# Block compression with the weight stationary and the cache streamed, three sequences at a time, and wider expert weight tiles

## The diff under test

The hidden layer of the compression swaps its operands: a 64x64 piece of `w1` is stationary, and the cache columns of up to three sequences (192, or 128 with two) are streamed. There are six groups, three of keys, then three of values, and two buffer sets of three sequences each. `w1` of one kind is held at a time, in both halves of the partitions, loaded in quarters; the quarters for the values are loaded as the last group of keys is done with them. The position rows are one more column of the first group of each kind. The hidden rows come out turned, so the transposes go. The diff also lays out the `gate` and `up` slots of the experts as 512 rows of 512 columns (2 KB a row), counted by a semaphore of their own.

```diff
-        w1d = take(2, HD, P)
-        posd = take(HD)
-        w2d = take(2, HD)
-        hid = take(2, P)
-        chd = take(2, P)
-        pz = take(2, P)
+        w1c = take(HD, P)
+        w2 = take(2, HD)
+        chid = take(16)
+        FREE = cursor[0]
+        chd = take(2, 3, NKV, NBLK)
...
-        pageA = take(2, NPG, KVC)
-        top_cmp = cursor[0]
-        pageB = ring[:, 0:4, :].rearrange("p (s u) (n x) -> p s (u n) x", s=2, n=8)
...
+        SEQ1 = NPG * KVC
+        SETS = (ARENA // 4 - 3 * SEQ1 - HD, 0)
...
+        GROUPS = [(0, 0, 3), (0, 3, 3), (0, 6, 2), (1, 0, 3), (1, 3, 3), (1, 6, 2)]
+        posn = [view(SETS[kvi] + 3 * SEQ1, HD, parts=64) for kvi in range(2)]
+        pw2w = view(SETS[0] + SEQ1, 4, KD, 256)
...
-        def cmp_page(eng, name, dst, n, pg):
-
-            src = a["cache_kv"][bass.ds(pg, 1), :, 0:2].rearrange("g l s k d -> (g l) s (k d)")
-            eng.dma_start(dst[:, :, n, :], src).then_inc(sem(name), 16)
+        def cmp_page(eng, name, i, j, n, pg):
+
+            src = a["cache_kv"][bass.ds(pg, 1), :, GROUPS[i][0]].rearrange("g l k d -> (g l) (k d)")
+            eng.dma_start(view(SETS[i % 2] + j * SEQ1 + n * KVC, KVC), src).then_inc(sem(name), 16)
+
+        def first_weight(eng, kvi, r, q):
+
+            src = a["cmp_w1"][kvi].rearrange("(l d) h -> l d h", d=HD)[:, 16 * q:16 * q + 16, :]
+            eng.dma_start(w1c[64 * r:64 * r + 64, 16 * q:16 * q + 16, :], src).then_inc(sem(f"w1_in{q}"), 16)
...
+            weights(2, RING)
+            for q in range(4):
+                first_weight(sp, 0, 1, q)
+            weights(RING, 8)
...
+            for i in range(1, len(GROUPS)):
+                kvi, b0, count = GROUPS[i]
+                for j in range(count):
+                    pages = [page((b0 + j) * NPG + n) for n in range(NPG)]
+                    if j == 0 and i == 1:
+                        sp.wait_ge(slot_used, 8)
+                    elif j == 0:
+                        sp.wait_ge(sem("cmp_used"), i - 1)
                     for n, pg in enumerate(pages):
-                        cmp_page(sp, name, dst, n, pg)
-
-            sp.wait_ge(sem("cmp_used"), NB - 1)
+                        cmp_page(sp, "cmp_inB" if i % 2 else "cmp_inA", i, j, n, pg)
...
                 if k < 22:
                     w = a["moe_w_up" if k % 2 else "moe_w_gate"][0]
-                    c0 = (k // 2) * 256
-                    src = w[e, :, c0:c0 + 256].rearrange("e (k p) n -> p (e k) n", p=P)
-                    dst = slot.rearrange("p (k n) -> p k n", k=KD)
+                    c0, cn, r0, kn = (512 * (k // 4), 512, 4 * P * (k % 4 // 2), 4) if k < 20 else (2560, 256, 0, KD)
+                    src = w[e, r0:r0 + kn * P, c0:c0 + cn].rearrange("e (k p) n -> p (e k) n", p=P)
+                    dst = slot.rearrange("p (k n) -> p k n", k=kn)
...
             def expert_slots(e, turn, k0=0):
                 for k in range(k0, 33):
                     last = k - MRING
-                    sp.wait_ge(slot_used, turn * EPAD + (M0 + (4 * (last // 4) + 4 if 0 <= last < 20 else last + 1)))
+                    if last < 0:
+                        sp.wait_ge(slot_used, turn * 11 + (M0 + k - 10))
+                    else:
+                        sp.wait_ge(sem("gu_mm"), turn * 11 + (2 * (last // 4) + 2 if last < 20 else 11))
                     expert_slot(e, turn, k)
...
-            gp.wait_ge(slot_used, START["pw1"] + 2)
-            pages = [page(n) for n in range(NPG)]
-            for n, pg in enumerate(pages):
-                cmp_page(gp, "cmp_in0", pageA, n, pg)
+            gp.wait_ge(sem("x_mm"), 1)
+            for j in range(GROUPS[0][2]):
+                pages = [page(j * NPG + n) for n in range(NPG)]
+                for n, pg in enumerate(pages):
+                    cmp_page(gp, "cmp_in0", 0, j, n, pg)
             gp.wait_ge(sem("pw1_ev"), 4)
...
                 sc.activation(acc[:, c, :], hT[:, c, :], ACT.Square).then_inc(sem("norm_sq"), 1)
+            for q in range(4):
+                first_weight(act, 0, 0, q)
+            for kvi in range(2):
+                act.dma_start(w2[:, kvi, :], a["cmp_w2"][kvi]).then_inc(sem("w2_in"), 16)
+            act.dma_start(posn[0], a["cmp_pos"][0]).then_inc(sem("w2_in"), 16)
...
+            def hidden_act(i):
+
+                kvi, b0, count = GROUPS[i]
+                act.wait_ge(sem("cmp_used"), i + 1)
+                bk = 2 * (i % 2)
+                if b0 == 0:
+                    c0 = NPG * NKV * count
+                    sc.activation(pbias[:, kvi:kvi + 1], ps[:, bk, c0:c0 + 1], ACT.Copy).then_inc(sem("pb_ready"), 1)
+                    act.wait_ge(sem("pb_ready"), kvi + 1)
+                for r in range(2):
+                    h = ps[:, bk + r, 0:NPG * NKV * count].rearrange("p (s n k) -> p s k n", s=count, k=NKV)
+                    dst = chd[:, i % 2, 0:count].rearrange("p s k (n r) -> p s k n r", r=2)[:, :, :, :, r]
+                    ins = sc.activation(dst, h, ACT.Silu, bias=pbias[:, kvi:kvi + 1])
                 ins.then_inc(sem("ch_ready"), 1)
...
+            def second_weight(q):
+
+                for r in range(2):
+                    first_weight(act, 1, r, q)
+
...
+            hidden_act(1)
+            for q in range(3):
+                act.wait_ge(sem("w1_used"), q + 1)
+                second_weight(q)
+                if q == 1:
+                    blocks_out(1)
+            act.wait_ge(sem("cmp_used"), 3)
+            second_weight(3)
+            hidden_act(2)
+            blocks_out(2)
+            hidden_act(3)
+            blocks_out(3)
+            hidden_act(4)
...
-            def hidden(b, d0, d1):
-
+
+            def hidden(i, d0, d1):
+
+                kvi, b0, count = GROUPS[i]
+                columns = NPG * NKV * count
+                bk = 2 * (i % 2)
                 if d0 == 0:
-                    name, before = ("cmp_in0", 0) if b == 0 else ("cmp_inB", b // 2) if b % 2 else ("cmp_inA", b // 2 - 1)
-                    pe.wait_ge(sem(name), (before + 1) * NPG * 16)
-                x = bufs[b % 2].rearrange("p s n (k d) -> p s (n k) d", k=NKV)
+                    if i == 0:
+                        pe.wait_ge(sem("cmp_in0"), 48 * 16)
+                    else:
+                        pe.wait_ge(sem("cmp_inB" if i % 2 else "cmp_inA"), (0, 48, 32, 96, 80, 128)[i] * 16)
+                    if b0 == 0:
+                        pe.wait_ge(sem("w2_in"), (3 + kvi) * 16)
+                    if i >= 2:
+                        pe.wait_ge(sem("ch_ready"), i - 1)
                 for d in range(d0, d1):
+                    if b0 == 0 and d % 16 == 0:
+                        pe.wait_ge(sem(f"w1_in{d // 16}"), 32 * (kvi + 1))
                     for r in range(2):
                         rows = slice(64 * r, 64 * r + 64)
-                        for kvi in range(2):
-                            ins = mm(ps[64 * kvi:64 * kvi + 64, 2 * (b % 2) + r, 0:P], x[rows, kvi, :, d],
-                                     w1d[rows, kvi, d, :], start=(d == 0), stop=(d == HD - 1), skip_group_check=True)
+                        n = columns + (1 if r == 0 and b0 == 0 else 0)
+                        x = base0[rows, SETS[i % 2]:SETS[i % 2] + n * HD].rearrange("p (c d) -> p c d", d=HD)[:, :, d]
+                        for half in range(2):
+                            out_rows = slice(64 * half, 64 * half + 64)
+                            ins = mm(ps[out_rows, bk + r, 0:n], w1c[rows, d, out_rows], x, start=(d == 0), stop=(d == HD - 1),
+                                     skip_group_check=True)
+                    if i == 2 and d % 16 == 15 and d < HD - 1:
+                        ins.then_inc(sem("w1_used"), 1)
                 if d1 == HD:
                     ins.then_inc(sem("cmp_used"), 1)
...
+            def project(i):
+
+                kvi, b0, count = GROUPS[i]
+                pe.wait_ge(sem("ch_ready"), i + 1)
+                if i == 0:
+                    pe.wait_ge(sem("pw1_scaled"), 8)
+                else:
+                    pe.wait_ge(sem("co_ev"), i)
+                for k in range(NKV):
+                    pr, q = divmod(k, 2)
+                    if kvi == 0:
+                        ins = mm(ps[64 * q:64 * q + 64, 4, pr * count * NBLK:(pr + 1) * count * NBLK], w2[:, 0, :],
+                                 chd[:, i % 2, 0:count, k, :], start=True, stop=True, skip_group_check=True)
+                    else:
+                        for j in range(count):
+                            ins = mm(ps[0:NBLK, 4 + j // 2, (j % 2) * KVC + k * HD:(j % 2) * KVC + (k + 1) * HD],
+                                     chd[:, i % 2, j, k, :], w2[:, 1, :], start=True, stop=True, skip_group_check=True)
                 ins.then_inc(sem("co_mm"), 1)
...
+            for i in range(1, 5):
+                hidden(i, 0, 32)
+                project(i - 1)
+                hidden(i, 32, HD)
+            hidden(5, 0, 8)
+            pe.wait_ge(sem("conv_done"), 1)
```

(164 more changed lines are left out.)

60 lines of the change are left out of this document (18 added, 42 removed).

## The computation

```python
def compress(rows, pos_emb, w1, w2):          # per sequence: 2048 rows, 4 heads of 64
    B, L, KVH, dh = rows.shape
    nc = L // BLOCK                           # BLOCK = 64, so 32 blocks per sequence
    blk = rows.reshape(B, nc, BLOCK, KVH, dh) + pos_emb[None, None, :, None, :]
    flat = jnp.transpose(blk, (0, 1, 3, 2, 4)).reshape(B, nc, KVH, BLOCK * dh)
    return jax.nn.silu(flat @ w1) @ w2        # w1: 4096 x 128, w2: 128 x 64
...
    kc = compress(full[:, :nc * BLOCK, 0], cmp_pos[0], cmp_w1[0], cmp_w2[0])
    vc = compress(full[:, :nc * BLOCK, 1], cmp_pos[1], cmp_w1[1], cmp_w2[1])
...
def swiglu(x, wg, wu, wd):
    return (jax.nn.silu(x @ wg) * (x @ wu)) @ wd
...
    for e in range(N_EXPERTS):
        out = out + combine[:, e:e + 1].astype(x.dtype) * swiglu(xf, wg[e], wu[e], wd[e])
```

## Where the time went without the edit

| What | Value |
|---|---|
| measured time, median of 3 | 1851.39 us |
| the profiled execution, its own time | 1849.78 us |
| its span | 1847.8 us |
| PE busy / PEld busy | 1696.4 us (92%) / 1272.5 us (69%) |
| first and last compression matmul (L1603), start | 109.9 and 301.6 us |
| compression matmul records (L1603) | 4096 |
| queue q1, 326016 packets | 396.72 MB, 65.5% of 16 DMA engines |

### One profiled run, no edit

The page is one execution under the profiler, slowest core; times in us unless marked ns, Lnnn a source line. Parts: engine busy times, 40 slices in busy tenths (PEclk is TensorE's granted clock), DMA queues, the critical chain, the costliest instruction groups (busy, mean ns, idle before and its releaser), DMA issues.

```text
span 1847.8 us, 42452 instructions
## 1 busy us (share of the span) xinstructions
PE 1696.4 (92%) x18838; PEld 1272.5 (69%) x18838; DVE 384.4 (21%) x842; ACT 261.4 (14%) x595; POOL 137.6 (7%) x198
## 2 busy tenths in 40 slices
PE   7969999799999899998885999989999999999972
PEld 5669998577777777666564994579456569855541
DVE  2999002200000301665513000000000000000002
ACT  2000001100000012555412000100010100001011
POOL 0272000110000001122201000000000000000001
PEclk9989999899999998999997899999999999999997
DMA  7964666494465462669767589999999999999995
GB/s 223 237 180 148 195 209 220 143 394 143 135 273 194 137 150 84 256 229 295 247 164 239 171 315 340 372 367 364 369 321 375 353 386 339 341 305 369 364 369 203
DMA packets 355937, 485.90 MB, mean 263 GB/s; under 512 B 32904, under 2 KB 313106, under 8 KB 355120
## 3 DMA queue, kind: packets, MB, share of 16 engines
q1 hardware_dynamic: 326016, 396.72, 65.5%
q0 software_dynamic: 13120, 45.15, 7.0%
q10 hardware_dynamic: 16624, 41.35, 6.5%
HBM read 450.52 MB, written 40.98 MB: 266 GB/s over the span
## 4 chain that ended last, share of the span: by engine, by line
PE 46%; issue 45%; DMA 3%; ACT 3%; DVE 2%; ACTq 1%; another core or an unknown queue 1%; POOL 0%; POOLq 0%; DVEq 0%
PE ps L1547 15%; PE ps L1603 9%; PE ps L1697 5%; PE ps L1719 2%; DMA arena<-in_conv_w_pw 2%; PE ps L1884 2%; PE ps L1742 2%; PE ps L1803 1%; PE ps L1895 1%; PE ps L1951 1%; PE ps L1799 1%; PE ps L1516 1%; ACT arena L949 1%; PE ps L1834 1%
## 5 line engine op out<-in xcount | busy, mean ns | idle before, releaser
L1547 PE MATMUL ps<-arena 128*128 128x288 f32 x1216 | 304.0, 414 | 6.2 <-DMA arena<-in_conv_w_pw 4.4
L1547 PEld LDWEIGHTS ps<-arena 128*128 128x128 f32 x1216 | 235.5, 194 | 73.4 <-DMA arena<-in_conv_w_pw 4.9
L2034 PE MATMUL ps<-arena 128*128 128x128 f32 x2112 | 239.5, 276 | 2.2 <-ACT arena L984 1.1
L2034 PEld LDWEIGHTS ps<-arena 128*128 128x128 f32 x2112 | 238.9, 193 | 3.5 <-issue 2.0
L2085 PE MATMUL ps<-arena 128*32 128x256 f32 x3520 | 203.9, 384 | 12.4 <-DMA arena<-in_moe_w_up 12.4
L2085 PEld LDWEIGHTS ps<-arena 128*32 128x32 f32 x3520 | 118.1, 111 | 84.0 <-DVE arena L1464 11.7
L1603 PE MATMUL ps<-arena 64*64 64x128 f32 x4096 | 159.4, 312 | 17.4 <-DMA arena<-in_cmp_w 13.1
L1603 PEld LDWEIGHTS ps<-arena 64*64 64x64 f32 x4096 | 155.4, 248 | 21.2 <-DMA arena<-in_cmp_w 13.6
L2120 PE MATMUL ps<-arena 128*32 128x256 f32 x2288 | 128.7, 380 | 9.7 <-DMA arena<-in_moe_w_down 9.7
L1464 DVE TENSOR_TENSOR arena<-arena,ps 64x256 f32<-64x256 f32 (+2 forms) x55 | 27.8, 505 | 447.0 <-ACT arena L1022 447.0
L1130 DVE SCALAR_TENSOR_TENSOR arena<-arena 128x256 f32<-128x256 f32 x240 | 119.8, 577 | 0.0
(11 more groups left out here) (347 smaller groups left out, 1304.5 us busy)
## 6 DMA issues: line engine op xcount, KB each, us to landing
arena<-in_moe_w_gate SPq DMA_DIRECT2D x88, 1024.0 KB, 11.8
arena<-in_moe_w_up SPq DMA_DIRECT2D x88, 1024.0 KB, 11.7
arena<-in_moe_w_down SPq DMA_DIRECT2D x88, 1024.0 KB, 12.5
arena<-in_cache_kv SPq DMA_DIRECT2D x176, 256.0 KB, 5.6
arena<-in_cache_kv POOLq DMA_DIRECT2D x80, 256.0 KB, 7.5
xg_scratch<-arena POOLq DMA_DIRECT2D x26, 512.0 KB, 17.7
arena<-in_conv_w_pw SPq DMA_DIRECT2D x12, 1024.0 KB, 12.0
arena<-in_ffn_w_gate SPq DMA_DIRECT2D x11, 1024.0 KB, 12.1
```

The lines of the kernel that those rows point to most:

```text
L1547: ins = mm(dst, w[:, k, c * P:(c + 1) * P], rhs[:, k, :], start=(k == 0), stop=(k == KD - 1))
L2034: ins = mm(dst, w[:, k, c * P:(c + 1) * P], XeT[:, k, :], start=(k == 0), stop=(k == KD - 1))
```

## A guess before measuring

TensorE was taken as the compression's limit, busy 49.99 of 50 us. Swap 30, dropped work 10 and earlier start 6, less 10 of new wait, gave 36 us; with 15 from the experts, 1851 - 51 = 1800 us, range 1775 to 1832.

## Measured

The edit cost 6.8% of the run time.

The changed kernel takes 1977.28 us (median of 4 runs, 1974.57 to 1978.70), the kernel before 1852.03 us beside it: a ratio of 1.0681, 95% interval 1.0657 to 1.0705. The span of the profiled execution grew from 1847.8 to 1976.2 us, by 128.4 us.

What follows compares the result with a forecast made beforehand.

Steps and rivals of the forecast that it cites:

- the pace of the stream: Compression matmuls: 43.5 ns for a record of 192 streamed columns and 39 ns for 128, 129 us for all records against 159.
- the 30 us forecast for the swap: Compression: 3072 records with weights stationary and cache columns streamed take 129 us against 159, so 30 us less.
- The rival: Compression: the 256-byte step halves the stream's pace, records take 87 and 58 ns, kernel near 1908 us; chance of slower 0.08.
- The other work and waits in the stage: Compression: the position products, the transposes and a part of the second products go, some 10 us less by estimate.
- The wait for the values' pages beside their weight: Compression, last group of keys: 20 us of work while pages and the values' weight need 30 us, so 10 us of new wait.
- The wider rows of the expert weights: Expert stage: rows of 2 KB should come near 380 GB/s, between 347 for 1 KB and 409 for 4 KB.
- the 15 us of waits that I took as saved: Expert stage: of TensorE's 12.4 + 9.7 us of waits for weights, 15 us are saved.

## Looking back

### Why the prediction was wrong

The forecast was 1800 us, 51 us faster; the kernel took 1977.28 us, 125 us slower (1852.03 beside it).

**The main cause: the strided stream.** The change streams cache columns that lie 256 bytes apart. A record of 192 such columns (a float32 matmul is two records in the trace) came every 100 ns, with four 64x64 quadrants at work. With the columns side by side it came every 40 ns, with a step of 8 bytes every 41, of 16 bytes every 80. Over the compression these matmuls kept TensorE busy for 296.8 us, and for 128.7 us with the columns side by side: the step cost some 168 us. The kernel before read the same strided columns as weights, and it paid as well, but less: 159.4 us, and 128.0 with the columns side by side (37 and 27 ns a record), some 31 us. The two prices differ by 137 us, and by 137.4 us TensorE's work on these matmuls grew. With a wait of 14.8 us, and less some 21 us of other work and waits in the stage, that makes the 131.4 us by which the compression grew.

Why the step costs the stream so much more is shown in part. Before, 4096 records loaded 64 strided columns each, 262,144 in all; after, each column is streamed twice, once for each half of the hidden width, 2048 x 192 + 1024 x 128 = 524,288. The time for a strided column is alike, 0.61 and 0.57 ns, as if the count were everything. It is not: with a weight piece twice as wide every column was streamed once, 262,144 again, and the matmuls still took 225.9 us, 0.86 ns a column. So streaming once gave back 71 us, and the other 66 us above the kernel before stay open; the wide piece was not run with its columns side by side.

**The step of the prediction that failed** was the pace of the stream: 43.5 ns for 192 columns and 129 us for all records, taken from an expert matmul whose operand lies side by side. That was right for such an operand (40 ns, 128.7 us) and not for this one (100 ns, 296.8 us). The row of before held a hint: loads of 64 columns took 38 ns, and I read that as the price of a load, not of a strided load. The kernel before with its loads side by side shows that a quarter of it was the step. It also shows that the 30 us forecast for the swap match what the kernel before paid for its step: with the columns side by side both forms take the same, 128.0 and 128.7 us.

**The rival was the right one**, that the step of 256 bytes slows the streamed operand, but at 8 in 100 it was held too unlikely, and it was sized at half pace and 1908 us. The pace fell to two fifths (100 ns against 40).

**A second cost was not in the sum at all and was hidden behind the first.** Keys and values loaded apart double the loads of cache pages for the same bytes. SyncE, whose queue issues them, needs about 8 us to issue the 16 loads of a sequence and 9 us to read its 16 page numbers into registers, and 208 loads took it 232.9 us. With the step taken away, TensorE waited 118.3 us for pages, the compression took 263 us and the kernel 1914.87 us, still slower than before; with fixed page numbers in place of the reads as well, 31.7 us, 173 us and 1824.87 us. So the arrangement would have gained 26 us only with both costs gone.

**Smaller terms.** The compression started 7.2 us earlier (6 forecast, from fewer bytes before the first group). That fits the bytes, since the kernel before with its bytes unchanged and the loads only asked for earlier started 4.6 us later, but no run shows it alone. The other work and waits in the stage fell by 21 us (10 forecast). The wait for the values' pages beside their weight was 14.8 us (10 forecast), and that it came near is luck: the last group of keys took 37 us and not 20, and the pages needed 52 us and not 30, nearly all of it the time in which SyncE issued the 48 loads and read page numbers. With fixed page numbers in place of the reads the wait was 13.8 us all the same, with the DMA engines full, so the transfers were not far behind. The issues and the wait in the changed kernel (start us, us, what):

```profile
214.36 49.97 SPq L486 DMA_DIRECT2D arena<-in_cache_kv  x48
...
266.44 27.95 PE L1628 MATMUL ps<-arena 64*64 64x193 f32 x256 [14.80 <-DMA arena<-in_cache_kv]
```

The wider rows of the expert weights came at 385 GB/s (380 forecast), but of the 15 us of waits that I took as saved the stage gave 2: alone, these tiles changed nothing (ratio 0.9993, 0.9981 to 1.0005). The step that failed there was to book the waits as saved, without asking when the first product can start: an expert of 128 rows needs the third tile loaded now where it needed the first, and a new wait of 6.2 us took what the rows gave. With that wait removed by computing in halves, the part gives 6 us (1844.69 us, ratio 0.9966, 0.9952 to 0.9980) and not 15: of the 22.1 us of waits for `up` and `down` tiles, 17.2 were still there, and why is not shown.

What else stays open: some 6 us by which the stages between the compression and the experts were longer in the changed kernel's profiled execution, and how the 11 us came about that fixed page numbers saved with the step in place.

### What to carry to other kernels

Before swapping stationary and streamed operands, count how many strided columns each form reads, and price them with a row of the same step in the same role, loaded or streamed; a pace taken from an operand that lies side by side says nothing about one that does not. When a transfer is cut in two, count what the issuing queue does for each piece, register reads included, since it turns into a wait as soon as the compute gets faster. A larger tile brings bytes sooner but starts work later: look at what the first product needs.

### What the runs showed of the hardware

- TensorE's reads at a step of 16 bytes took twice the time of 8 bytes or none (80 ns against 41 and 40 for 192 columns, four quadrants), with little difference at 16, 64 and 128 bytes (78 to 83 ns) and 100 ns at 256.
- A weight load pays for the step too, though less: 64x64 loads with 128 streamed columns came 37 ns apart at 256 bytes and 27 ns side by side.
- Four strided streams at once (64x64 weight pieces) took 400 ns for 192 columns each, two at once (64x128 pieces) 312 ns: by these figures they share part of a limit.
- One read of a page number into a register of SyncE's queue took 0.55 us, about as much as issuing one page load (0.52 us).
- After the wait for pages the granted clock was 0.50, the lower level of 1.2 GHz, while the engine stood still and for the first records behind it (36 records in 10 us):

```profile
260.00:270.00 10.00, 3.56 (x36) 1.91 (x40) 0.50 0.49 152
```
